# Eight of sixteen query chunks loaded early into idle memory, and the first twelve picks taken in groups of two

## The chip, the cores and the metric

The kernel runs on one core of a Trainium2 chip. The metric is the device time of one execution in microseconds (us), lower being better. A core has TensorE (matrix products, clock levels 1.2 and 2.4 GHz), VectorE (DVE in the profile), ScalarE (ACT), GpSimd (POOL, here only an issuer of DMAs), SyncE (SP, likewise) and 16 DMA engines.

## The reference, cut to what matters

A trunk of two layers over 256 tokens of width 1024, all in f32. Each layer is a token mixer followed by a retrieval layer over 16384 single-neuron experts:

```python
q = (h @ w_q).reshape(B, S, 8, 2, 128)                  # 1024 -> 2048 columns: 16 chunks of 128
sk = einsum('bshpd,hpnd->bshpn', q, sub_keys)           # per head two halves, 128 keys each
top_s, top_i = top_k(sk, 16)                            # 16 best of each half
# 256 sums of pairs, the 16 best of them: expert_idx and, by softmax, gates (8 heads x 16 = 128 picks a token)
act = gelu(einsum('tkd,td->tk', u[expert_idx], h), approximate=False)
y = einsum('tk,tkd->td', gates * act, v[expert_idx])
x = x + gate2 * y
```

Before it comes the mixer (input projection, two attention branches, branch products, output product `merged @ w_out`), and conditioning vectors are made from `c_act @ ada_w`, whose columns are multiplied on VectorE.

## The kernel before, in words

**Weights as chunks.** Every weight matrix comes as chunks of 128 columns, 128 x 1024 f32, 0.5 MB; a layer has 66, the last 16 (`M_WQ` + 0 to 15) those of `w_q`. SyncE loads them in order into the four places of `raw` (L466). ScalarE writes the high part of a chunk to `wsp` (L420, `act_high`), VectorE the rest (L427, `dve_low`), and TensorE multiplies both parts (`product`, 24 matmuls, L448). `wsp` has four places too. A place of `raw` is free for the next load when `split_done` says that its chunk is split. Splits run three chunks ahead of products (`AHEAD`): in step c of the query products VectorE splits chunk c+3.

**The query products.** In steps c = 0 to 15 TensorE makes chunk c, and after every second step the subkey scores of one head (L697). VectorE finds the best picks: `TOPK_WQ` lists in which step which part (0 to 3) of which unit is done. A unit is 16 picks of one token half (head u for units 0 to 7, the other 128 tokens for 8 to 15). Part 3 (for unit 0 also part 2, for eight picks) ends with the expert numbers, and `index_done` lets GpSimd gather.

**The picks.** There are 256 picks a layer. For pick n GpSimd gathers 128 rows of 8 KB (the expert's u and v, 1 MB in all, L1464) into one of the 14 places of a ring. VectorE makes the dot product with h (L1259, `pick_dots`), ScalarE the gelu (L886), VectorE multiplies by the gate (L1274, `pick_weights`), ScalarE writes a diagonal matrix with these numbers (L895, `pick_diag`), and TensorE adds the v rows to the output through it (L707, `add_pick`, 4 matmul records a pick). Then the place is free (`slot_done`). Dots, gelu, weights and diagonals go in groups of four picks (`GROUP_OF`). The first two groups lie inside the query products, placed by `DOTS_WQ`, `GATES_WQ`, `GELU_WQ`, `DIAG_WQ` and `PICKS_WQ`; the others follow them, each with a part of the top-k of the unit three ahead (`LOOK`). The dots read h by tokens from PSUM, which TensorE makes for the first half after step 7 and for the second after step 15 (`h2_by_tokens`, L680).

**The ring.** Places 0 to 7 lie in the large memory `big`, which holds attention data earlier in the layer and is idle by then; places 8 to 11 are the four places of `wsp`, free one by one once the last four query chunks are multiplied; places 12 and 13 lie over `hs`, the source of the products, and are free after the second `h2_by_tokens`. `SLOT_OF` gives the place of each pick: picks 12 and 13 have places 8 and 9, picks 18 to 21 have places 10 to 13, and from then on a place is used again every 14 picks. GpSimd issues the gathers strictly in the order of picks, each after `slot_done` of the pick that had its place; a gather that waits holds up all behind it.

Of the kernel before, what the change touches and what calls it, by code (L numbers as in the profile page):

```python
# [42 lines left out]
KD = D // P  # L43
T = 256
# [63 lines left out]
RING_BIG = RING - LATE  # L108
CYCLE = [0, 1, 2, 3, 8, 9, 4, 5, 6, 7, 10, 11, 12, 13]
SLOT_OF = list(range(RING_BIG)) + [r for n, r in sorted(  # L110
    (RING_BIG + CYCLE.index(r) + RING * t - (min(t, 4) if r in (8, 9) else 0), r)
    for r in range(RING) for t in range(SLOTS // RING + 2))][:SLOTS - RING_BIG]
USES = [[n for n in range(SLOTS) if SLOT_OF[n] == r] for r in range(RING)]
# [4 lines left out]
SHORT = [(n, n + 2) for n in range(SLOTS - PICKS, SLOTS - 2, 2)] + [(SLOTS - 2, SLOTS - 1), (SLOTS - 1, SLOTS)]  # L118
GROUP_OF = [(n, n + GROUP) for n in range(0, SLOTS - PICKS, GROUP)] + SHORT
GROUPS = len(GROUP_OF)  # L120
EARLY = SLOTS // TT + 16
SIG_STEPS = (21, 22, 23)
# [16 lines left out]
RU = 8  # L139
B_SQ = B_GT  # L140
B_ADA0 = B_SQ + 8 * T
B_H = B_Y
# [70 lines left out]
def build(nc, depth, consts, stream, ada, ada_pairs, subkeys, params, xT, cB, pos, final_g, pairs, outT):  # L213
    with ExitStack() as ctx:
# [70 lines left out]
        topk_done = sem("topk_done")  # L285
        index_done = sem("index_done")
        row_in = [sem(f"row_in{r}") for r in range(RING)]
        h2tok_done = sem("h2tok_done")
# [66 lines left out]
        def row(L, n):  # L355
            r = SLOT_OF[n]
            if r < RING_BIG:
                return col(r * ROW, ROW)
            r -= RING_BIG
            return late[:, nth(L, SPLITS, SPLITS + r) % W if r < W else r, :]  # L360
# [48 lines left out]

        def raw_landed(eng, L, n, i=0):  # L410

            n = nth(L, SPLITS, n, i, 4)
            eng.wait_ge(landed[n % RAW], (n // RAW + 1) * 16)

        def act_high(act, L, m, i=0):

            raw_landed(act, L, m, i)

            act.wait_ge(chunk_done, nth(L, SPLITS, m + 1, i, 4))
            nc.scalar.activation(split(L, m, 0, 0, CH), raw[:, nth(L, SPLITS, m) % RAW, :],  # L420
                                 ACT.Copy).then_inc(hi_done, 1)

        def dve_low(dve, L, m, i=0):


            dve.wait_ge(hi_done, nth(L, SPLITS, m + 1, i, 4))
            nc.vector.tensor_tensor(split(L, m, 1, 0, CH), raw[:, nth(L, SPLITS, m) % RAW, :],  # L427
                                    split(L, m, 0, 0, CH).bitcast(F32),
                                    ALU.subtract).then_inc(split_done, 1)
# [28 lines left out]
        def _(sp):  # L458
# [3 lines left out]

            def load(n, L, i, per):

                n = nth(L, SPLITS, n, i, per)
                sp.dma_start(raw[:, n % RAW, :], stream[n, :, :]).then_inc(landed[n % RAW], 16)  # L466

            def load_next(L, n, i=0, per=4):

                sp.wait_ge(split_done, nth(L, SPLITS, n - RAW + 1, i, per))  # L470
                load(n, L, i, per)

# [10 lines left out]
            load_first(3)  # L483
            load(0, 0, 0, 0)
            load_first(4)
            load_first(5)
            load(1, 0, 0, 0)
            load_first(6)
            load_first(7)
            load(2, 0, 0, 0)  # L490
            load(3, 0, 0, 0)
# [28 lines left out]
        def _(pe):  # L520
# [193 lines left out]
            for L in range(depth):  # L714
# [48 lines left out]
                for c in range(2, N_WQ):  # L763
                    by_features(L, M_WQ + c, E_WQ + c)
                    if c >= 4 and c % 2 == 0:
                        head_subkeys(L, c // 2 - 1)
                    if c == 7:
# [19 lines left out]
        def _(act):  # L787
# [114 lines left out]
            for L in range(depth):  # L902
# [75 lines left out]
                for c in range(N_WQ):  # L978
# [13 lines left out]
                    for g, step in enumerate(DIAG_WQ):  # L992
                        if step == c:
                            pick_diag(L, g)
                store_subkeys(L, 7)
                for g in range(GROUPS):
                    if g >= len(DIAG_WQ):
                        pick_gelu(L, g)
                        pick_diag(L, g)
                    if g == EARLY // GROUP - 2:  # L1000
# [3 lines left out]
                    if g == EARLY // GROUP + 4:  # L1004

                        act.wait_ge(x0_taken, L + 1)
                        nc_act.activation(col(B_SQT, KD * P).rearrange("p (k t) -> p k t", t=P),
                                          token_half(x[:, :], 0), ACT.Square).then_inc(sq0_done, 1)
                    if L + 1 < depth and GROUP_OF[g][1] == SLOTS - 6:
# [3 lines left out]
                        act_high(act, L + 1, 1)  # L1013
                    if g == EARLY // GROUP + 8:
# [4 lines left out]
                    if g % 4 == 0 and g // 4 + 1 < UNITS:  # L1019
                        pick_exp(L, g // 4 + 1)  # L1020
                act.preload_act_table_set("natural_log_exp_and_others")
# [11 lines left out]
        def _(dve):  # L1033
# [269 lines left out]
            for L in range(depth):  # L1303
# [62 lines left out]
                for c in range(N_WQ):  # L1366
                    if M_WQ + c + AHEAD < SPLITS:
                        dve_low(dve, L, M_WQ + c + AHEAD)
                    for n, step in enumerate(ADA_WQ):
                        if step == c:  # L1370
                            ada_next(L, ADA_OUT + N_OUT + n)
                    if c == DOTS_WQ[0]:
# [4 lines left out]
                    for g, step in enumerate(GATES_WQ):  # L1377
                        if step == c:
                            pick_weights(L, g)
                    for step, u, part in TOPK_WQ:  # L1380
# [8 lines left out]
                for u in range(UNITS):  # L1389
                    if u:  # L1390
                        unit_gates(L, u)
                    for q, g in enumerate(g for g in range(GROUPS) if GROUP_OF[g][0] // PICKS == u):
                        if g >= len(DOTS_WQ):
                            pick_dots(L, g)
                        if u + LOOK < UNITS:
# [5 lines left out]
                        if g == EARLY // GROUP + 2:  # L1401
# [4 lines left out]
                        if g == EARLY // GROUP + 10:  # L1406
                            dve.wait_ge(rms0_done, L + 1)
# [3 lines left out]
                        if L + 1 < depth:  # L1411
                            if u == ADA_UNIT:
                                ada_next(L, N_ADA - 4 + q)
# [21 lines left out]
        def _(pool):  # L1435
            g = nc.gpsimd
            for L in range(depth):
# [14 lines left out]
                def gather(n):  # L1452
# [3 lines left out]
                    if before >= 0:  # L1456
                        pool.wait_ge(slot_done, L * SLOTS + USES[r][before] + 1)
                    elif RING_BIG <= r < RING_BIG + W:

                        pool.wait_ge(chunk_done, (L + 1) * SPLITS + r - RING_BIG + 1)  # L1460
                    elif r >= RING_BIG + W:

# [84 lines left out]
```

## Time and profile before

| | |
|---|---|
| time, median of 3 runs | 1796.01 us (1795.46 to 1796.23) |
| profiled execution, its own time | 1796.63 us |
| its span in the profile | 1794.8 us |
| TensorE busy | 1485.2 us (83%) |
| VectorE busy | 1330.4 us (74%) |
| DMA moved | 663.24 MB, mean 370 GB/s |
| DMA rate in slices 8 to 20 and 27 to 39 of 40 | 421 or 422 GB/s |

Of the two stretches at 421 GB/s each is the pick stage of one layer; the slower slices ahead of each are the mixer and the query products. Busy time of TensorE is modelled for pipelined matmuls. The profiled execution is 0.6 us above the median.

### The profile page before, as it was taken

What the parts mean: (1) busy time and instruction counts of PE and PEld (TensorE: products, weight loads), DVE (VectorE), ACT (ScalarE), POOL (GpSimd) and SP (SyncE); (2) the same over time, 40 slices, a digit from 0 to 9 for tenths busy, and PEclk for the clock granted to TensorE, in tenths of its full rate; (3) what the DMA queues carried; (4) which work ended last, traced back from release to release, by engine and by line L of the source; (5) the groups of instructions that cost most, each with busy time, mean ns of one, the idle gap of its engine ahead of it and who ended that gap; (6) DMA issues with size and microseconds to landing.
All of it is one profiled execution on the core that took longest, in us unless ns stands there. A gap on an engine that the chain in (4) does not pass through costs nothing.

```text
span 1794.8 us, 17891 instructions
## 1 busy us (share of the span) xinstructions
PE 1485.2 (83%) x6040; PEld 886.1 (49%) x6040; DVE 1330.4 (74%) x3039; ACT 577.5 (32%) x1285; POOL 510.6 (28%) x556
## 2 busy tenths in 40 slices
PE   3999999877778787777799999997777778887787
PEld 2999896333233333333378998853333333333333
DVE  7898898776776777675579886986777676777554
ACT  3565542221222222221245664331222222221222
POOL 0000014433334343334200000243333333433430
PEclk8999999989989999999999999999898988989999
DMA  9877879999999999999967754999999999999995
GB/s 382 275 263 261 293 300 400 421 421 421 422 421 422 421 421 421 422 421 421 421 222 261 255 194 131 370 421 421 421 422 421 421 422 421 421 422 421 422 421 221
DMA packets 102619, 663.24 MB, mean 370 GB/s; under 512 B 11776, under 2 KB 11904, under 8 KB 31488
## 3 DMA queue, kind: packets, MB, share of 16 engines
q0 software_dynamic: 79488, 578.85, 78.6%
q1 hardware_dynamic: 23040, 83.26, 13.2%
q8 instruction: 48, 0.79, 0.2%
q14 instruction: 43, 0.35, 0.1%
HBM read 661.01 MB, written 1.05 MB: 369 GB/s over the span
## 4 chain that ended last, share of the span: by engine, by line
DMA 45%; PE 36%; DVE 13%; ACT 2%; issue 2%; SPq 1%; POOL 0%; DVEq 0%; ACTq 0%
DMA big<-pairs,big 24%; DMA late<-pairs,big 21%; PE yac L707 15%; PE acc L448 10%; PE pg L448 5%; DVE big L1259 2%; DVE wsp L427 1%; DVE late L1259 1%; DVE big L1079 1%; PE acc L601 1%; DVE big L1145 1%; PE acc L574 1%; DVE big L1144 1%; ACT big L895 1%; DMA big<-ada 1%
## 5 line engine op out<-in xcount | busy, mean ns | idle before, releaser
L707 PE MATMUL yac<-big 128*128 128x512 f32 x1216 | 605.2, 646 | 190.0 <-ACT big L895 190.0
L707 PEld LDWEIGHTS yac<-big 128*128 128x128 f32 x1216 | 240.7, 204 | 533.8 <-issue 273.9
L1464 POOL DMA_INDIRECT big<-pairs,big x304 | 289.6, 953 | 599.1 <-PE yac L707 492.3
L707 PE MATMUL yac<-late,big 128*128 128x512 f32 x832 | 401.0, 624 | 58.0 <-ACT big L895 58.0
L707 PEld LDWEIGHTS yac<-late,big 128*128 128x128 f32 x832 | 164.0, 201 | 285.0 <-issue 198.1
L1464 POOL DMA_INDIRECT late<-pairs,big x208 | 199.4, 959 | 275.9 <-PE yac L707 248.1
L1259 DVE CUSTOM_DVE_ANT_0 big<-big,acc 128x1024 f32<-128x1024 f32 x148 | 179.9, 1220 | 113.4 <-DMA big<-pairs,big 113.1
L448 PE MATMUL acc<-hs,wsp 128*128 128x256 f32 x2016 | 260.1, 287 | 3.6 <-DVE wsp L427 3.6
L886 ACT ACTIVATE big<-big 128x4 f32<-128x4 f32 (+1 forms) x138 | 28.3, 205 | 709.6 <-DVE big L1259 709.6
L448 PEld LDWEIGHTS acc<-hs,wsp 128*128 128x128 f32 x2016 | 247.3, 192 | 10.7 <-issue 9.9
L1259 DVE CUSTOM_DVE_ANT_0 big<-big,pg 128x1024 f32<-128x1024 f32 x156 | 187.4, 1219 | 78.0 <-DMA big<-pairs,big 77.5
L895 ACT ACTIVATE big<-con,big 128x128 f32<-128x128 f32 x512 | 164.6, 390 | 227.3 <-DVE big L1274 226.8
L1259 DVE CUSTOM_DVE_ANT_0 late<-late,acc 128x1024 f32<-128x1024 f32 x108 | 131.2, 1220 | 87.0 <-DMA late<-pairs,big 86.7
L420 ACT ACTIVATE wsp<-raw 128x1024 fp32r<-128x1024 f32 x132 | 138.8, 1056 | 117.6 <-PE acc L448 58.6
L427 DVE TENSOR_TENSOR wsp<-raw,wsp 128x1024 fp32r<-128x1024 f32 x132 | 160.8, 1222 | 20.9 <-ACT wsp L420 19.6
L1259 DVE CUSTOM_DVE_ANT_0 late<-late,pg 128x1024 f32<-128x1024 f32 x100 | 120.7, 1219 | 60.6 <-DMA late<-pairs,big 60.5
L1443 POOL DMA_DIRECT2D big<-ada_pairs x40 | 21.4, 536 | 368.8 <-DVE big L1079 336.2
L1079 DVE CUSTOM_DVE_ANT_0 big<-big 128x1024 f32<-128x1024 f32 x96 | 116.4, 1220 | 13.1 <-DMA big<-ada_pairs 8.6
L448 PE MATMUL pg<-hs,wsp 128*128 128x256 f32 x768 | 96.6, 286 | 5.9 <-DVE hs L1073 5.8
L448 PEld LDWEIGHTS pg<-hs,wsp 128*128 128x128 f32 x768 | 93.7, 191 | 7.3 <-issue 6.8
L1144 DVE MAX8 big<-big 128x8 f32<-128x128 f32 (+1 forms) x192 | 64.9, 338 | 5.1 <-DVE big L1386 0.4
L1145 DVE FIND_INDEX8 big<-big 128x8 uint32<-128x128 f32 (+1 forms) x192 | 63.3, 330 | 0.0
(137 smaller groups left out, 1018.6 us busy)
## 6 DMA issues: line engine op xcount, KB each, us to landing
raw<-stream SPq DMA_DIRECT2D x132, 512.0 KB, 4.5
big<-ada_pairs POOLq DMA_DIRECT2D x40, 1024.0 KB, 7.2
big<-ada SPq DMA_DIRECT2D x16, 512.0 KB, 13.7
big<-pairs,big POOLq DMA_INDIRECT x304, 21.5
late<-pairs,big POOLq DMA_INDIRECT x208, 22.0
big<-subkeys SPq DMA_DIRECT2D x2, 1024.0 KB, 13.6
x<-xT SPq DMA_DIRECT2D x1, 1024.0 KB, 10.1
con<-consts SPq DMA_DIRECT2D x1, 706.0 KB, 4.6
```

What stands on the lines that cost most here:

```text
L420: nc.scalar.activation(split(L, m, 0, 0, CH), raw[:, nth(L, SPLITS, m) % RAW, :], ACT.Copy).then_inc(hi_done, 1)
L427: nc.vector.tensor_tensor(split(L, m, 1, 0, CH), raw[:, nth(L, SPLITS, m) % RAW, :], split(L, m, 0, 0, CH).bitcast(F32), ALU.subtract).the ...
L448: mm = pe.matmul(out, split(L, m, a, k * P, (k + 1) * P), hs[:, b, k * T:(k + 1) * T], start=(k == k0 and n == 0), stop=(k == k1 - 1 and n ...
L707: mm = pe.matmul(yac[:, 2 * t + w, :], diag(n), row(L, n)[:, D + w * 512:D + (w + 1) * 512], start=(n % (SLOTS // TT) == 0), stop=(n % (SL ...
L886: nc_act.activation(col(Q_ACT + n, end - n), col(Q_DOT + n, end - n), ACT.Gelu).then_inc(gelu_done, 1)
L895: nc_act.activation(diag(n), ident, ACT.Copy, scale=col(Q_ACT + n)).then_inc(diag_done, 1)
L1079: return v.tensor_tensor_reduce(w, w, cact, 1.0, 0.0, ALU.mult, ALU.add, out)
L1144: d.link(v.max(best, values))
L1145: return v.max_index(index, best, values)
L1259: ins = v.tensor_tensor_reduce(row(L, n)[:, 0:D], row(L, n)[:, 0:D], h2, 1.0, 0.0, ALU.mult, ALU.add, col(Q_DOT + n))
L1443: pool.dma_start(adab(a % SA, AP * CH), ada_pairs[n // AP, :, :]).then_inc(ada_in[a // AP % AB], 16)
L1464: g.indirect_dma_start(row(L, n), None, pairs, bass.IndirectOffsetOnAxis(ap=col(Q_IDX + n).bitcast(U32), axis=0)).then_inc(row_in[SLOT_OF[ ...
```

## The change

SyncE loads query chunks 4 to 11 not through `raw` but into eight pieces of `big` that are idle then (`PARK_AT`). It issues these eight loads back to back as soon as chunk 0 of the query is split (in step 5 of the output products) and the output products' source is made; chunk 12 follows at once into `raw`, which now sees 58 chunks a layer (`streamed`). ScalarE and VectorE split chunks 4 to 11 from where they lie. The pieces lie inside places of the ring. So the first gather into such a place waits until its chunks are split: with the places' new order (`BIG_PLACES`), pick 2 for chunk 4, pick 3 for chunk 5, pick 4 for chunk 7, pick 5 for chunk 9, pick 6 for chunk 10, pick 7 for chunk 11; picks 0 and 1 wait for none.

The first twelve picks go in six groups of two. Their dots lie in steps 5 to 10 (before, groups of four in steps 8 and 10), weights one step later, gelu and diagonals two, the additions on TensorE three (steps 8 to 13; before, 11 and 13). h by tokens is made after step 5, the exponentials of unit 0 move from step 6 to 4. On VectorE the parts 2 and 3 of unit 1 move from steps 5 and 6 to 9 and 10, unit 2 to steps 13 to 15. The ring's order becomes: picks 8 to 15 use places 0 to 7 again, pick 16 and 17 places 0 and 1, 18 and 19 places 8 and 9, 20 and 21 places 2 and 3, 22 and 23 places 10 and 11, 24 to 27 places 4 to 7, 28 and 29 places 12 and 13; from then on every 14 picks. The core of the diff:

```diff
-TOPK_WQ = ((1, 0, 0), (1, 0, 1), (1, 0, 2), (2, 0, 3), (4, 1, 0), (4, 1, 1), (5, 1, 2), (6, 1, 3),
-           (9, 2, 0), (9, 2, 1), (11, 2, 2), (11, 2, 3))
-DOTS_WQ = (8, 10)
-GATES_WQ = (9, 11)
-GELU_WQ = (9, 11)
-DIAG_WQ = (10, 12)
-PICKS_WQ = (11, 13)
+TOPK_WQ = ((1, 0, 0), (1, 0, 1), (1, 0, 2), (2, 0, 3), (4, 1, 0), (4, 1, 1), (9, 1, 2), (10, 1, 3),
+           (13, 2, 0), (14, 2, 1), (14, 2, 2), (15, 2, 3))
+H2TOK_WQ = 5
+EARLY_PICKS = 12
+DOTS_WQ = (5, 6, 7, 8, 9, 10)
+GATES_WQ = tuple(c + 1 for c in DOTS_WQ)
+GELU_WQ = tuple(c + 2 for c in DOTS_WQ)
+PICKS_WQ = tuple(c + 3 for c in DOTS_WQ)
-EXP_WQ = 6
+EXP_WQ = 4
...
-CYCLE = [0, 1, 2, 3, 8, 9, 4, 5, 6, 7, 10, 11, 12, 13]
+CYCLE = [0, 1, 8, 9, 2, 3, 10, 11, 4, 5, 6, 7, 12, 13]
+SLOT_OF = (list(range(RING_BIG)) * 2 + CYCLE * (SLOTS // RING))[:SLOTS]
...
+BIG_PLACES = (2, 4, 5, 3, 0, 1, 6, 7)
+PARK_AT = (5 * ROW + CH, 3 * ROW + CH, 0, CH, ROW, ROW + CH, 6 * ROW, 7 * ROW)
+PARKED = len(PARK_AT)
+M_PARK = M_WQ + 4
+STREAMED = SPLITS - PARKED
...
+        def chunk_raw(L, m):
+
+            if parked(m):
+                return col(PARK_AT[m - M_PARK], CH)
+            return raw[:, streamed(L, m) % RAW, :]
...
                 for n in range(RAW, SPLITS):
+                    if n == M_PARK:
+
+                        sp.wait_ge(src_done, nth(L, 4 * KD, 3 * KD))
+                        sp.wait_ge(split_done, nth(L, SPLITS, M_WQ + 1))
+                        for j in range(PARKED):
+                            load_parked(L, j)
+                    if parked(n):
+                        continue
                     load_next(L, n)
...
-                    elif RING_BIG <= r < RING_BIG + W:
+                    elif r < RING_BIG:
+
+                        inside = [j for j, at in enumerate(PARK_AT) if at // ROW == BIG_PLACES[r]]
+                        if inside:
+                            pool.wait_ge(split_done, nth(L, SPLITS, M_PARK + inside[-1] + 1))
+                    elif r < RING_BIG + W:
```

In the loop after the query products, the top-k parts 0, 1 and 2 of unit 3, which VectorE made after the dots of picks 0, 4 and 8, now come directly behind each other, since the dots of picks 0 to 11 are done; the dots of picks 12 to 15 come after them.

## Rows read from the trace of the kernel before

**Rows 1.** The page: busy share of the 16 DMA engines in 40 slices

```profile
DMA  9877879999999999999967754999999999999995
```

**Rows 2.** The page: the chain that ended last, by engine

```profile
DMA 45%; PE 36%; DVE 13%; ACT 2%; issue 2%; SPq 1%; POOL 0%; DVEq 0%; ACTq 0%
```

**Rows 3.** Windows: us, busy of each engine, PEclk, DMA share, GB/s

```profile
225.00:230.00 5.00, 5.00 (x40) 4.83 (x38) 5.00 (x10) 1.73 (x3) 0.00 (x0) 0.93 0.01 3
240.00:310.00 70.00, 66.73 (x436) 54.32 (x434) 60.87 (x167) 25.19 (x51) 25.56 (x25) 1.00 0.98 393
310.00:893.00 583.00, 459.19 (x975) 191.33 (x976) 403.90 (x988) 132.77 (x359) 219.53 (x233) 0.94 1.01 421
384.00:386.00 2.00, 2.00 (x3) 0.78 (x3) 1.91 (x4) 0.43 (x2) 0.00 (x0) 0.50 1.03 430
```

**Rows 4.** Timeline of GpSimd: start us, us, what it issued, idle before

```profile
213.77 0.53 POOL L1443 DMA_DIRECT2D big<-ada_pairs  x1 [6.77 <-DVE big L1079]
...
239.76 1.72 POOL L1464 DMA_INDIRECT big<-pairs,big  x1 [7.51 <-DVE big L1197]
...
272.06 0.94 POOL L1464 DMA_INDIRECT big<-pairs,big  x1 [21.82 <-PE yac L707]
...
305.07 0.94 POOL L1464 DMA_INDIRECT big<-pairs,big  x1 [0.85 <-PE yac L707]
...
1116.75 1.72 POOL L1464 DMA_INDIRECT big<-pairs,big  x1 [81.29 <-DVE big L1197]
```

**Rows 5.** Landing of gathers issued at 1150.54, 239.76, 308.50, 1187.00, in turn

```profile
DMA to landing us min/median/max: 5.6/5.6/5.6
...
DMA to landing us min/median/max: 7.2/7.2/7.2
...
DMA to landing us min/median/max: 12.4/12.4/12.4
...
DMA to landing us min/median/max: 10.5/10.5/10.5
```

**Rows 6.** Timeline of VectorE around the query products of layer 0

```profile
211.12 1.22 DVE L427 TENSOR_TENSOR wsp<-raw,wsp 128x1024 fp32r<-128x1024 f32 x1
...
229.05 1.22 DVE L1079 CUSTOM_DVE_ANT_0 big<-big 128x1024 f32<-128x1024 f32 x1
...
250.16 1.23 DVE L427 TENSOR_TENSOR wsp<-raw,wsp 128x1024 fp32r<-128x1024 f32 x1
...
251.30 0.42 DVE L1166 TENSOR_TENSOR big<-big 128x256 f32<-128x256 f32 x1
...
261.13 1.22 DVE L1259 CUSTOM_DVE_ANT_0 big<-big,pg 128x1024 f32<-128x1024 f32 x1
...
302.16 0.16 DVE L1274 TENSOR_TENSOR big<-big 128x4 f32<-128x4 f32 x1 [6.64 <-ACT big L886]
...
309.80 0.16 DVE L1274 TENSOR_TENSOR big<-big 128x4 f32<-128x4 f32 x1
```

**Rows 7.** Tile raw, layer 0: idle time ahead, us, times

```profile
  DMA raw<-stream: 7.4, 4
```

**Rows 8.** Chain in the query products: start us, us, what

```profile
249.82 2.87 PE acc L448 x24
252.69 3.57 PE pg L680 x32
...
259.14 0.89 PE yac L697 x8
...
269.56 6.87 PE yac L707 x16
```

**Rows 9.** Timeline of TensorE: start us, us, what, idle before

```profile
298.03 3.74 PE L680 MATMUL acc<-con,hs 128*128 128x128 f32 x32
302.81 7.13 PE L707 MATMUL yac<-big 128*128 128x512 f32 x16 [1.04 <-ACT big L895]
...
383.61 6.62 PE L707 MATMUL yac<-big 128*128 128x512 f32 x8 [2.99 <-ACT big L895]
```

More of the change, by code:

```diff
@@ L118 @@
 SHORT = [(n, n + 2) for n in range(SLOTS - PICKS, SLOTS - 2, 2)] + [(SLOTS - 2, SLOTS - 1), (SLOTS - 1, SLOTS)]
-GROUP_OF = [(n, n + GROUP) for n in range(0, SLOTS - PICKS, GROUP)] + SHORT
+GROUP_OF = [(n, n + 2) for n in range(0, EARLY_PICKS, 2)] + [
+    (n, n + GROUP) for n in range(EARLY_PICKS, SLOTS - PICKS, GROUP)] + SHORT
 GROUPS = len(GROUP_OF)
+GROUP_AT = {lo: g for g, (lo, hi) in enumerate(GROUP_OF)}
 EARLY = SLOTS // TT + 16
@@ L170 @@
 assert B_SMALL + 184 <= B_ADA
+assert PARK_AT[0] >= B_MG and PARK_AT[1] >= B_SQ + KD * T and PARK_AT[1] + CH <= B_H
+assert PARK_AT[5] + CH <= B_GT and RING_BIG * ROW <= B_QP
 assert B_MG + 14 * CH <= B_CACT and B_ADA0 + 2 * CH <= B_Y and B_CACT + D <= B_ADA and 2 * CH == ROW
@@ L286, in build @@
         index_done = sem("index_done")
+        parked_in = [sem(f"parked_in{j}") for j in range(PARKED)]
         row_in = [sem(f"row_in{r}") for r in range(RING)]
@@ L357, in row @@
             if r < RING_BIG:
-                return col(r * ROW, ROW)
+                return col(BIG_PLACES[r] * ROW, ROW)
             r -= RING_BIG
@@ L408, in token_half, with parked, streamed, raw_landed @@
             return tensor.rearrange("p (k t) -> p k t", t=T)[:, k0:k1, t * P:(t + 1) * P]
-        def raw_landed(eng, L, n, i=0):
-            n = nth(L, SPLITS, n, i, 4)
-            eng.wait_ge(landed[n % RAW], (n // RAW + 1) * 16)
+        def parked(m):
+            return M_PARK <= m < M_PARK + PARKED
+        def streamed(L, m):
+            return L * STREAMED + m - (PARKED if m >= M_PARK else 0)
+        def chunk_raw(L, m):
+            if parked(m):
+                return col(PARK_AT[m - M_PARK], CH)
+            return raw[:, streamed(L, m) % RAW, :]
+        def raw_landed(eng, L, m):
+            if parked(m):
+                eng.wait_ge(parked_in[m - M_PARK], (L + 1) * 16)
+            else:
+                n = streamed(L, m)
+                eng.wait_ge(landed[n % RAW], (n // RAW + 1) * 16)
         def act_high(act, L, m, i=0):
[L417 to L421, printed above, removed]
+            m += 4 * i
+            raw_landed(act, L, m)
+            act.wait_ge(chunk_done, nth(L, SPLITS, m + 1))
+            nc.scalar.activation(split(L, m, 0, 0, CH), chunk_raw(L, m), ACT.Copy).then_inc(hi_done, 1)
         def dve_low(dve, L, m, i=0):
-            dve.wait_ge(hi_done, nth(L, SPLITS, m + 1, i, 4))
-            nc.vector.tensor_tensor(split(L, m, 1, 0, CH), raw[:, nth(L, SPLITS, m) % RAW, :],
+            m += 4 * i
+            dve.wait_ge(hi_done, nth(L, SPLITS, m + 1))
+            nc.vector.tensor_tensor(split(L, m, 1, 0, CH), chunk_raw(L, m),
                                     split(L, m, 0, 0, CH).bitcast(F32),
@@ L461, in _, with load, load_next, load_parked @@
             sp.dma_start(cact, cB).then_inc(c_in, 16)
[L463 to L471, printed above, removed]
+            def load(L, m):
+                n = streamed(L, m)
+                sp.dma_start(raw[:, n % RAW, :], stream[nth(L, SPLITS, m), :, :]).then_inc(landed[n % RAW], 16)
+            def load_next(L, m):
+                before = m - RAW
+                if before < M_PARK + PARKED <= m:
+                    before -= PARKED
+                sp.wait_ge(split_done, nth(L, SPLITS, before + 1))
+                load(L, m)
+            def load_parked(L, j):
+                sp.dma_start(col(PARK_AT[j], CH), stream[nth(L, SPLITS, M_PARK + j), :, :]).then_inc(parked_in[j], 16)
             def load_first(k):
@@ L483, in _ @@
             load_first(3)
-            load(0, 0, 0, 0)
+            load(0, 0)
             load_first(4)
             load_first(5)
-            load(1, 0, 0, 0)
+            load(0, 1)
             load_first(6)
             load_first(7)
-            load(2, 0, 0, 0)
-            load(3, 0, 0, 0)
+            load(0, 2)
+            load(0, 3)
             sp.dma_start(fg[:, :], final_g).then_inc(gain_in, 16)
@@ L766, in _ @@
                         head_subkeys(L, c // 2 - 1)
-                    if c == 7:
+                    if c == H2TOK_WQ:
                         h2_by_tokens(0)
@@ L991, in _ @@
                             pick_gelu(L, g)
-                    for g, step in enumerate(DIAG_WQ):
-                        if step == c:
                             pick_diag(L, g)
@@ L1018, in _ @@
                         inverse_root(0, P).then_inc(rms0_done, 1)
-                    if g % 4 == 0 and g // 4 + 1 < UNITS:
-                        pick_exp(L, g // 4 + 1)
+                    if GROUP_OF[g][0] % PICKS == 0 and GROUP_OF[g][0] // PICKS + 1 < UNITS:
+                        pick_exp(L, GROUP_OF[g][0] // PICKS + 1)
                 act.preload_act_table_set("natural_log_exp_and_others")
@@ L1371, in _ @@
                             ada_next(L, ADA_OUT + N_OUT + n)
+                    for g, step in enumerate(GATES_WQ):
+                        if step == c:
+                            pick_weights(L, g)
                     if c == DOTS_WQ[0]:
@@ L1376, in _ @@
                             pick_dots(L, g)
-                    for g, step in enumerate(GATES_WQ):
-                        if step == c:
-                            pick_weights(L, g)
                     for step, u, part in TOPK_WQ:
@@ L1391, in _ @@
                         unit_gates(L, u)
-                    for q, g in enumerate(g for g in range(GROUPS) if GROUP_OF[g][0] // PICKS == u):
+                    for g in (g for g in range(GROUPS) if GROUP_OF[g][0] // PICKS == u):
+                        q, offset = divmod(GROUP_OF[g][0] % PICKS, GROUP)
                         if g >= len(DOTS_WQ):
                             pick_dots(L, g)
-                        if u + LOOK < UNITS:
+                        if u + LOOK < UNITS and offset == 0:
                             if q == 0 and u + LOOK < 8:
@@ L1400, in _ @@
                             pick_weights(L, g)
[L1401 removed]
+                        if g == GROUP_AT[EARLY + 8]:
                             dve.wait_ge(y0T_done, L + 1)
@@ L1411, in _ @@
                         if L + 1 < depth:
-                            if u == ADA_UNIT:
+                            if u == ADA_UNIT and offset == 0:
                                 ada_next(L, N_ADA - 4 + q)
```

15 lines of the change are left out of this document (6 added, 9 removed).

## The prediction, made before the changed kernel was run

> **What bounds the kernel now.** Start with the DMA shares by slice [rows 1]: nines almost everywhere, 4 to 8 in the mixers. The chain that ended last gives DMA the largest share [rows 2]. The windows say why: in layer 0's pick stage, 310 to 893 us, DMA moves 421 GB/s at a share of 1.01, nothing idle [rows 3]. A gather is 1.049 MB, so 2.49 us at that rate, and 256 of them 637 us a layer. In this stage only the landing of a late gather counts: whatever lands pick 24 earlier moves the end by as much, and the rest of the layer follows at 2.49 us a pick. So I measure both kernels at the landing of pick 24 (the first one late enough; see below). Before, GpSimd issued it at 308.50 and it landed 12.4 later, at 320.9, in layer 0; in layer 1 at 1187.00 plus 10.5, at 1197.5 [rows 5].
>
> Ahead of that the stream is thinner: 393 GB/s over 240 to 310 [rows 3], that is 27.5 MB, of which nine are chunks of 0.524 MB (query 9 to 15 and the next layer's first two). GpSimd issues pick 0 at 239.76 and pick 7 some ten us later, and then stands 21.82 us, until pick 0 has been added and its place is free, at 272.06 [rows 4]. ScalarE also waits 7.4 us for chunks behind gathers in the same DMA engines [rows 7]. Both is what the change touches.
>
> **The parked loads.** They are issued when chunk 0 of the query is split, in step 5 of the output products: the split starts at 211.12 and takes 1.22 us [rows 6]. Nine chunks (4 to 12) are 4.7 MB, 11.2 us at 421 GB/s. The cover is the norm ahead of the query: 225 to 230 moves 3 GB/s [rows 3]. The pair of conditioning columns issued at 213.77 [rows 4] shares the engines; at half the rate its 1 MB takes 5 us in place of 2.5, and VectorE wants it at 229.05 [rows 6], 15 us after issue. Cost: nothing; without the idle norm it would be up to 11 us a layer. The gain: six chunks (9 to 14) leave the stretch after 240, 7.5 us of DMA time a layer, and ScalarE's 7.4 us of waiting go. Chunk 15 waits for split 3 and is loaded before 240 too, worth another 1.2. But these are worth something only if gathers fill the time.
>
> **The new waits on GpSimd.** Pick 5's place holds chunks 8 and 9, pick 6's chunk 10, pick 7's chunk 11. Chunk 9 is split in step 6, chunk 10 in step 7, chunk 11 in step 8, and GpSimd issues in order, so everything behind pick 5 waits with it. I follow VectorE, in layer 0's time. Up to the split of chunk 8 at 250.16 its order is as before; a split takes 1.14 (250.16 to 251.30) [rows 6], a dot (1.22 busy, overlapping likewise) the same 1.14, the gates of a unit about 0.5.
>
> - Step 5: split 8, gates, dots 0 and 1 to 254.0. h by tokens comes 5.2 us earlier on TensorE (product 5 ends at 243.9, plus 3.57 [rows 8]: 247.5) and is ready. Step 6: split 9 to 255.2; GpSimd issues some 0.27 later (semaphore and start), at 255.45.
> - The queue has then run nearly dry (picks 0 to 4 land by 257). The price of a gather into a dry queue is 5.6 (layer 1's pick 8) to 7.2 us (layer 0's pick 0, whose issue took 0.78 longer than usual, so 6.4) [rows 4, 5]; I take 6.0, the middle of 5.6 and 6.4. Pick 5 lands at 261.45. VectorE has done dots 2, 3, 4 and split 10 by 260.2: idle 1.2, and 0.3 before it for a gelu.
> - Step 8: split 11 to 263.7, so pick 7 is issued at 264.0 and lands at 270.0. In between VectorE wants the gelu of picks 4 and 5, which stands on ScalarE behind the store of product 9. TensorE reaches that after product 8 and one head (2.87 and 0.89) and two additions (6.87 for four, so 3.44) [rows 8]: product 9 ends near 264.2, gelu near 265.05. Idle 1.3, then dot 6 to 266.3 and idle 3.7 for pick 7.
> - Step 9: split 12, weights, pick 8 (issued right after 7, 2.5 later in landing), idle 0.1; pick 9, idle 1.4. In layer 0 the next layer's first chunk is loaded just then, 1.25 more.
> - After that VectorE has no stop: picks 10 to 15 have landed before their turn, and product work runs ahead. TensorE ends its queries and the second h by tokens near 306 (before, 301.8 [rows 9], now with four more picks).
>
> New idle time of VectorE: 8.0 us, in layer 0 9.25. What it replaces: before, VectorE stood 6.64 us until 302.16, behind ScalarE, and 0.21 besides; then it had the weights of picks 12 to 15 at 309.80 [rows 6]. The order of dots and top-k changes, the sum of its work doesn't, save three more weight instructions (0.24). So the weights of picks 12 to 15 come at 309.80 - 6.85 + 9.25 + 0.24 = 312.4 in layer 0, and at 311.2 in layer 0's time in layer 1 (1188.2; layer 1 issues its first gather 876.99 later, at 1116.75 [rows 4]).
>
> **The ring behind it.** Places 12 and 13 no longer serve picks 20 and 21 but 28 and 29, and pick 24 has the place of pick 12, not that of pick 10. By then pick 23 is issued (it needs product 15, near 301) and lands near 310. Pick 24 needs the addition of pick 12: weights to TensorE 0.65 (302.16 to 302.81 [rows 6, 9]), start of an addition to GpSimd's issue 2.3 (302.81 to 305.07 [rows 9, 4]). And TensorE has then stood some 7 us. After 2.99 us of idling, at 383.61, its eight records took 6.62 us [rows 9], against some 3.6, at a granted clock of 0.50, so 1.2 GHz [rows 3]: 1.5 more for each pick. I take that, 2.3 + 1.5 = 3.8. Pick 24: 312.4 + 0.65 + 3.8 = 316.9, dry queue, 6.0 more: lands at 322.9 against 320.9. Layer 1: 1188.2 + 0.65 + 3.8 + 6.0 = 1198.7 against 1197.5. From there picks 25 on have freed places at 1.7 to 3.3 us each, and 28 and 29 need none, so the DMA is full again. Sum: +2.0 and +1.2, 3.2 us.
>
> Tails: ScalarE waits for pick 243's addition in place of 249's ahead of the next layer's splits. Both layers end on the last landings, equal in order: nothing.
>
> **The sum.** 1796.63 (the profiled execution) + 3.2 = 1799.8; against the median, 1796.01, 1799.2. I say 1799. A measurement of this kernel can tell about 0.2%, 3.6 us, from no change; the forecast lies just inside. Its own range: the three dry-queue landings (5, 7, 24) at 5.6 and a full clock (3.8 down to 2.3) give -1.2 - 1.5 a layer, so 1794; landings at 7.2 give +3.6 a layer, so 1806.
>
> A rule that speaks about the price: the Trainium skill, "DMA: Bandwidth & Descriptors", section on the anatomy of one DMA on the gpsimd path, fits 2.0 us plus bytes over 436 GB/s, 4.4 us for 1 MB. No gather of the rows landed that fast (5.6 at least). With it the sum would fall by 1.6 for each of six landings, 9.6 us, to an estimated 1790.
>
> **The rivals.** *A: the gathers keep VectorE fed, faster.* If landings in this stretch are short, or TensorE's additions early enough, the 8 us of new idle time shrink. Without any, weights 12 to 15 would be ready near 303, but TensorE is busy to 306; pick 24 would be issued near 308.5 and land at 314.2, 6.7 earlier: 1796 - 13.4 = 1783. It decides from 3.4 us less idle time a layer on (that is 3.2 + 3.6 over two layers). For it: the 7.5 us of chunks gone, ScalarE's waits gone, the first place free near 260.5 in place of 272. Against it: pick 7 can't be issued before split 11, which is behind dot 5, which waits for split 9.
>
> *B: a dry queue costs as the first gather of a layer, slower.* One mechanism: 7.2 us at picks 5, 7 and 24 in both layers, 1.2 more each, 7.2 in all: 1806. It decides from 6.1 us on. For it: both layers' pick 0 came first into an empty queue, as these do. Against it: the 0.78 us longer issue.
>
> *C: the parking stands in the way of the output products.* SyncE's nine loads come at once, conditioning columns behind them; if these came later than 229.05, each us would count twice. 1800 to 1805; 10 us of room speak against it.
>
> **Chances.** Forecast's own case (within 1794 to 1803) 0.50, A 0.25, B 0.20, C 0.05. The own case lies 0.38 within 0.2% (1792.4 to 1799.6) and 0.12 above it; A is 0.24 faster and 0.01 within; B gives 0.01 within, C nothing. So faster 0.24, same 0.40, slower 0.36. The range from 1786 to 1806 leaves out the far end of A and of B.
>
> **What the profile after would show.** GpSimd's issues of picks 5, 6, 7 standing after the splits of chunks 9, 10 and 11 (near 255.5, 259, 264); VectorE idle some 1 and 4 us for picks 5 and 7; no wait of ScalarE for chunks in the query products; a hole in the DMA of some 8 us before pick 24, issued near 317, landing near 323. TensorE idle 306 to 313, then at 1.2 GHz. The prediction fails if the landings of picks 5 and 7 are clearly under 5.6 us, if GpSimd's waits don't follow the splits, or if the DMA is full through 310 to 320.

## The result, and the profile after

The changed kernel takes 1801.52 us (median of 10 runs), the kernel before 1796.24 in the runs beside it: ratio 1.0033 with an interval of 1.0023 to 1.0043. One of the ten executions of the kernel before took 6829 us and has no part in the ratio; ratios, here and below, are taken over all executions and can differ from the quotient of two medians (here 1.0029). The time lies inside the forecast's own range (1794 to 1803), but 0.33% is "slower by over 0.2%" (given a chance of 0.36) and not "within 0.2%" (given 0.40): 5.3 us came where 3.2 had been summed. The profiled execution took 1801.98 us, its span is 1800.2.

The page of the kernel after, DMA share by slice and the chain by engine; they answer to [rows 1, 2]:

```profile
span 1800.2 us, 17903 instructions
...
DMA  9777889999999999999967755889999999999995
...
DMA 48%; PE 33%; DVE 15%; ACT 2%; issue 2%; SPq 1%; POOL 0%; DVEq 0%; ACTq 0%; POOLq 0%
```

In layer 1 the two slices behind the mixer (26 and 27 of 40) fell from 9 to 8; in layer 0 a slice of 45 us hides the loss. In the chain DMA has gained three points and VectorE two, and TensorE has lost three. The windows of the kernel after, with the columns of [rows 3] (310 to 320 and 320 to 330 had 421 GB/s before; the columns end with TensorE's granted clock, the DMA share and GB/s):

```profile
240.00:310.00 70.00, 67.08 (x443) 55.19 (x441) 59.06 (x160) 25.74 (x52) 23.71 (x24) 1.00 0.91 364
310.00:320.00 10.00, 6.08 (x8) 2.61 (x9) 9.65 (x30) 1.69 (x6) 0.94 (x1) 0.66 0.28 95
320.00:330.00 10.00, 10.00 (x25) 4.39 (x24) 8.91 (x24) 5.73 (x13) 6.56 (x7) 1.00 0.96 362
...
225.00:230.00 5.00, 5.00 (x36) 5.00 (x36) 5.00 (x11) 1.87 (x5) 0.00 (x0) 0.79 1.02 416
```

The parked chunks have filled the empty 225 to 230 window, 3 GB/s before [rows 3], 416 now. The price stands in 310 to 320: 95 GB/s, and TensorE's granted clock at 0.66, a mixture of its two levels. GpSimd's timeline of the kernel after shows where the hole comes from (picks 0 and 4 to 8, then 23 to 26; compare [rows 4]):

```profile
240.60 1.72 POOL L1510 DMA_INDIRECT big<-pairs,big  x1 [7.88 <-DVE big L1237]
...
247.94 0.94 POOL L1510 DMA_INDIRECT big<-pairs,big  x1 [1.81 <-DVE wsp L454]
256.37 0.94 POOL L1510 DMA_INDIRECT big<-pairs,big  x1 [7.50 <-DVE wsp L454]
259.86 0.94 POOL L1510 DMA_INDIRECT big<-pairs,big  x1 [2.55 <-DVE wsp L454]
264.69 0.94 POOL L1510 DMA_INDIRECT big<-pairs,big  x1 [3.90 <-DVE wsp L454]
265.94 0.94 POOL L1510 DMA_INDIRECT big<-pairs,big  x1 [0.30 <-issue]
...
302.62 0.94 POOL L1510 DMA_INDIRECT late<-pairs,big  x1 [2.83 <-PE acc L475]
317.98 0.94 POOL L1510 DMA_INDIRECT big<-pairs,big  x1 [14.42 <-PE yac L749]
320.55 0.94 POOL L1510 DMA_INDIRECT big<-pairs,big  x1 [1.63 <-PE yac L749]
322.26 0.94 POOL L1510 DMA_INDIRECT big<-pairs,big  x1 [0.78 <-PE yac L749]
```

The releaser "DVE wsp L454" is a split: picks 5, 6 and 7 wait for the splits of chunks 9, 10 and 11. The 21.82 us stop of [rows 4] is gone, and one of 14.42 us has come ahead of pick 24. How long the gathers issued at 256.37, 264.69, 317.98 and 322.26 took to land, in turn (as [rows 5]):

```profile
DMA to landing us min/median/max: 5.7/5.7/5.7
...
DMA to landing us min/median/max: 5.8/5.8/5.8
...
DMA to landing us min/median/max: 5.6/5.6/5.6
...
DMA to landing us min/median/max: 7.6/7.6/7.6
```

VectorE's timeline of the kernel after (as [rows 6]): four of its six new stops, and the weights of picks 12 to 15.

```profile
229.53 1.22 DVE L1119 CUSTOM_DVE_ANT_0 big<-big 128x1024 f32<-128x1024 f32 x1
...
262.06 1.22 DVE L1299 CUSTOM_DVE_ANT_0 big<-big,pg 128x1024 f32<-128x1024 f32 x1 [1.04 <-DMA big<-pairs,big]
...
265.81 0.16 DVE L1314 TENSOR_TENSOR big<-big 128x2 f32<-128x2 f32 x1 [1.39 <-ACT big L928]
...
270.48 1.22 DVE L1299 CUSTOM_DVE_ANT_0 big<-big,pg 128x1024 f32<-128x1024 f32 x1 [3.37 <-DMA big<-pairs,big]
...
283.39 1.22 DVE L1299 CUSTOM_DVE_ANT_0 big<-big,pg 128x1024 f32<-128x1024 f32 x1 [1.08 <-DMA big<-pairs,big]
...
313.27 0.16 DVE L1314 TENSOR_TENSOR big<-big 128x4 f32<-128x4 f32 x1
```

And TensorE's timeline of the kernel after from the second h by tokens on (as [rows 9]): it stands 6.37 us, and picks 12 to 17 then take 13.21.

```profile
303.81 3.74 PE L722 MATMUL acc<-con,hs 128*128 128x128 f32 x32
313.93 13.21 PE L749 MATMUL yac<-big 128*128 128x512 f32 x24 [6.37 <-ACT big L937]
```

Issue plus time to landing gives the kernel's pace. In layer 0 pick 24 lands at 323.6 (before, 320.9 [rows 5]), pick 25 at 326.2, pick 26 at 329.9 (before, 325.9), and only from there on every 2.5 us. So the loss is 2.6 us at pick 24 and 3.9 at pick 26; 0.84 us of each is there already at the first gather, issued at 240.60 and not at 239.76 [rows 4]. In layer 1 they land at 1201.3 and 1207.8, against 1197.5 and 1202.4, of which 2.04 us is inherited: its first gather is issued at 1118.79, not 1116.75 [rows 4]. Layer 1's own loss is 1.8 at pick 24 and 3.4 at pick 26. The last dot product is 4.14 us later than before, the end of the span 5.4.

### The profile page after: what moved, and what is told of

Same layout as the page of the kernel before. It is cut to its first block, busy times and chain, and to the rows that moved or that the text cites. A ratio compares the mean times of both kernels' runs of the same rounds, so it can differ in the third digit from the quotient of the medians.

```text
span 1800.2 us, 17903 instructions
## 1 busy us (share of the span) xinstructions
PE 1478.1 (82%) x6040; PEld 881.6 (49%) x6040; DVE 1332.3 (74%) x3045; ACT 577.9 (32%) x1291; POOL 509.7 (28%) x556
## 4 chain that ended last, share of the span: by engine, by line
DMA 48%; PE 33%; DVE 15%; ACT 2%; issue 2%; SPq 1%; POOL 0%; DVEq 0%; ACTq 0%; POOLq 0%
DMA big<-pairs,big 25%; DMA late<-pairs,big 22%; PE yac L749 13%; PE acc L475 9%; PE pg L475 5%; DVE big L1299 2%; DVE wsp L454 2%; DVE big L1185 2%; DVE big L1119 1%; DVE big L1184 1%; DVE late L1299 1%; PE acc L643 1%; PE acc L616 1%; ACT big L937 1%; DMA big<-ada 1%
## 5 line engine op out<-in xcount | busy, mean ns | idle before, releaser
L749 PE MATMUL yac<-big 128*128 128x512 f32 x1232 | 597.7, 633 | 147.2 <-ACT big L937 147.1
L1510 POOL DMA_INDIRECT big<-pairs,big x308 | 294.9, 957 | 564.1 <-PE yac L749 432.3
L1510 POOL DMA_INDIRECT late<-pairs,big x204 | 193.2, 947 | 315.9 <-PE yac L749 298.6
L1299 DVE CUSTOM_DVE_ANT_0 big<-big,pg 128x1024 f32<-128x1024 f32 x160 | 192.6, 1219 | 97.2 <-DMA big<-pairs,big 96.7
L475 PEld LDWEIGHTS acc<-hs,wsp 128*128 128x128 f32 x2016 | 246.4, 191 | 10.6 <-issue 9.8
L1299 DVE CUSTOM_DVE_ANT_0 late<-late,pg 128x1024 f32<-128x1024 f32 x96 | 115.8, 1219 | 56.0 <-DMA late<-pairs,big 55.8
L447 ACT ACTIVATE wsp<-raw 128x1024 fp32r<-128x1024 f32 x116 | 121.9, 1055 | 105.5 <-PE acc L475 58.6
L454 DVE TENSOR_TENSOR wsp<-raw,wsp 128x1024 fp32r<-128x1024 f32 x116 | 141.3, 1220 | 19.1 <-ACT wsp L447 18.6
```

The lines of the kernel that those rows point to most:

```text
L447: nc.scalar.activation(split(L, m, 0, 0, CH), chunk_raw(L, m), ACT.Copy).then_inc(hi_done, 1)
L454: nc.vector.tensor_tensor(split(L, m, 1, 0, CH), chunk_raw(L, m), split(L, m, 0, 0, CH).bitcast(F32), ALU.subtract).then_inc(split_done, 1)
L475: mm = pe.matmul(out, split(L, m, a, k * P, (k + 1) * P), hs[:, b, k * T:(k + 1) * T], start=(k == k0 and n == 0), stop=(k == k1 - 1 and n ...
L749: mm = pe.matmul(yac[:, 2 * t + w, :], diag(n), row(L, n)[:, D + w * 512:D + (w + 1) * 512], start=(n % (SLOTS // TT) == 0), stop=(n % (SL ...
L1299: ins = v.tensor_tensor_reduce(row(L, n)[:, 0:D], row(L, n)[:, 0:D], h2, 1.0, 0.0, ALU.mult, ALU.add, col(Q_DOT + n))
L1510: g.indirect_dma_start(row(L, n), None, pairs, bass.IndirectOffsetOnAxis(ap=col(Q_IDX + n).bitcast(U32), axis=0)).then_inc(row_in[SLOT_OF[ ...
```

## The experiments

All are compared with the kernel before, which ran on the same chip in alternating rounds; its medians were 1796.8 to 1797.4. A time "under after" is the difference of two ratios, taken of 1797 us. The edits are to the changed kernel. "After" is the changed kernel itself, 1.0033.

**1. Places 12 and 13 given back to the early picks.** Picks 24 and 25 use them, as picks 20 and 21 did before; they need no addition, only the second h by tokens.

```diff
-CYCLE = [0, 1, 8, 9, 2, 3, 10, 11, 4, 5, 6, 7, 12, 13]
+CYCLE = [0, 1, 8, 9, 2, 3, 10, 11, 12, 13, 4, 5, 6, 7]
```

> The changed kernel with one line of the ring's order changed: places 12 and 13, free after the second h by tokens near 308 us, serve picks 24 and 25 (not 28 and 29), and places 4 to 7 serve picks 26 to 29. Theory (what costs is that pick 24's place is pick 12's): pick 24 is issued near 308 instead of 318 and lands near 316.7, right behind pick 23; pick 26 now waits for pick 12 and lands near 323.6 instead of 329.9. That is 6 us less in each layer: 1789 us, against 1801.5 for the changed kernel and 1796.2 for the one before. Rival (VectorE's chain is the bound, and places only pass the hole on by two picks): 1796 to 1801. Rival (the cost lies in the small groups or the parked loads): 1801 as measured.

Measured: 1791.52 us, ratio 0.9974 (0.9965 to 0.9984), 0.59% under after, some 10.6 us. GpSimd's timeline of this kernel, picks 24 and 26, and then its window 310 to 320:

```profile
308.08 0.94 POOL L1510 DMA_INDIRECT late<-pairs,big  x1 [4.08 <-PE acc L722]
...
317.66 0.94 POOL L1510 DMA_INDIRECT big<-pairs,big  x1 [7.41 <-PE yac L749]
```

```profile
310.00:320.00 10.00, 6.21 (x11) 2.84 (x12) 9.62 (x31) 1.69 (x6) 1.81 (x3) 0.66 0.81 318
```

Two gathers now lie in the hole (318 GB/s in place of 95). Pick 24 lands at 316.6, pick 26 at 323.4, 6.4 us before after's. The expected 1789 was a little low; both rivals (1796 and more) fall. The order of the places alone turns a change that gains into one that loses.

**2. Four parked chunks in place of eight.** Chunks 8 to 15 come through `raw` as before; picks 5 to 7 have no split to wait for.

```diff
-PARK_AT = (5 * ROW + CH, 3 * ROW + CH, 0, CH, ROW, ROW + CH, 6 * ROW, 7 * ROW)
+PARK_AT = (5 * ROW + CH, 3 * ROW + CH, 0, CH)
```

> The changed kernel with only four chunks parked (4 to 7); chunks 8 to 15 go through the raw buffer. So picks 5, 6 and 7 wait for no split. Theory: they are issued near 248 to 251 us and pick 7 lands near 266 or 267 instead of 270.5, VectorE's idle time for picks 5, 7, 9 and 11 (1.0, 3.4, 1.3 and 1.1 us) goes, the weights of picks 12 to 15 come some 5 us earlier, and TensorE adds pick 12 near 308.6 instead of 313.9, with no long stop before it. Pick 24 lands 6 to 7 us earlier in each layer: about 1788 us. Rival (the landings don't matter, the ring's order alone makes the hole): 1799 to 1801. Rival (fewer parked chunks give the contention back): chunks 12 to 15 delay the gathers, 1794 to 1798.

Measured: 1802.99 us, 1.0034 (1.0022 to 1.0045), no better than after. The waits of picks 5 to 7 on splits are gone, and the time is not. Pick 7's issue and its landing in this kernel, and VectorE's stop for it:

```profile
250.97 1.36 POOL L1510 DMA_INDIRECT big<-pairs,big  x1 [0.30 <-issue]
```

```profile
DMA to landing us min/median/max: 18.5/18.5/18.5
```

```profile
269.47 1.22 DVE L1299 CUSTOM_DVE_ANT_0 big<-big,pg 128x1024 f32<-128x1024 f32 x1 [2.06 <-DMA big<-pairs,big]
```

It is issued 13.7 us earlier than in after and lands at 269.5 against 270.5, with pick 0 issued 0.7 us earlier in this execution. Picks 4 to 7 land 3.3 to 3.8 us apart and not 2.5: chunks of 0.524 MB, issued from 251.54 on, land after 8.0 to 9.2 us, ahead of gathers that were issued before them. VectorE's stops stay too: behind the first gather they add up to 7.5 us in layer 0, in after to 8.5. My expectation was wrong: the waits on splits had taken the place of this contention at about the same price.

**3. The parked loads alone.** Groups of four, steps of top-k, dots and additions, and the order of places as before; the eight parked loads and the waits on them as in after.

```diff
-EARLY_PICKS = 12
-DOTS_WQ = (5, 6, 7, 8, 9, 10)
+EARLY_PICKS = 0
+DOTS_WQ = (8, 10)
...
-CYCLE = [0, 1, 8, 9, 2, 3, 10, 11, 4, 5, 6, 7, 12, 13]
+CYCLE = [0, 1, 2, 3, 8, 9, 4, 5, 6, 7, 10, 11, 12, 13]
```

> The parked loads alone: eight chunks parked and the waits of picks 2 to 7 on the splits kept, but groups of four, steps, top-k schedule and the ring's order of the kernel before. Theory (parking itself gains, the early groups and the ring lose it): picks 0 to 7 land by 271 us; the first place is free near 272 us as before, pick 8 lands near 278 instead of 280, and the DMA has six chunks fewer, so pick 24 lands near 317.6 instead of 320.9: 3.3 us less in each layer, 1789.5 us. Rival (parking costs by itself, by the waits on the splits or by its place in the output products): 1797 to 1801. Rival (the chunks' transfers were hidden anyway): 1796.

Measured: 1797.36 us, 1.0001 (0.9993 to 1.001): nothing. Two rows of its GpSimd timeline, picks 7 and 8:

```profile
262.82 0.94 POOL L1515 DMA_INDIRECT big<-pairs,big  x1 [0.30 <-issue]
273.03 0.94 POOL L1515 DMA_INDIRECT big<-pairs,big  x1 [9.27 <-PE yac L752]
```

Without chunks in the way the gathers of picks 0 to 7 are done by 270.3, and then the queue is empty, since no place is free before 273.03. The stream is full again from 310 on (421 GB/s), with pick 24 at 321.6 (before, 320.9; the first gather is 1.0 us later here). The chunks' transfers had filled time that nothing else could use. The rival at 1796 holds.

**4. TensorE kept at work over its stop.** Six matmuls of constants, whose result is overwritten unused, behind the second h by tokens.

```diff
                 h2_by_tokens(1)
+                pe.wait_ge(sk_taken, nth(L, 8, 8))
+                for _ in range(6):
+                    pe.matmul(yac[:, 2, :], ident, con[:, 0:512], start=True, stop=True)
```

> The changed kernel with six extra 128x512 matmuls on TensorE after the second h by tokens, into a part of PSUM that is not in use then (its later sums start anew): some 5 us of work in the stop of 6.4 us ahead of pick 12, and nothing else. It measures what the clock costs there. Theory (TensorE falls to 1.2 GHz in the stop, and picks 12 to 17 take 13.2 us in place of 10.6): pick 24 is issued 1.3 to 1.5 us earlier and pick 26 up to 2.6, so 1.5 to 2.6 us less in each layer, 1796 to 1798.5 us, against 1801.5. Rival (the clock doesn't matter, since picks 24 to 27 are 2.5 us apart in the DMA anyway): 1801. Rival (the extra work ends after the diagonals of pick 12 are ready and delays it): 1802 to 1804.

Measured: 1799.55 us, 1.0012 (1.0003 to 1.0021), 0.21% or some 3.8 us under after. TensorE's timeline of this kernel; in 310 to 320 its granted clock is 1.00:

```profile
306.88 5.32 PE L820 MATMUL yac<-con 128*128 128x512 f32 x12
313.33 10.57 PE L749 MATMUL yac<-big 128*128 128x512 f32 x24 [1.12 <-ACT big L940]
```

Picks 12 to 17 take 10.57 us in place of 13.21. From the start of the additions to the issue of pick 24 it is 2.25 us (313.33 to 315.58) in place of 4.05 (313.93 to 317.98): 1.8 us at pick 24. In layer 1 it lands 3.9 us earlier (1197.4), of which 1.65 us is an earlier first gather. So it is some 4 us in both layers.

**5. Dots of picks 12 to 15 ahead of the top-k parts.** VectorE makes them first, then part 0 of unit 3, the weights, then parts 1 to 3 (in after, parts 0 to 2 first).

```diff
...
+                        if u == 0 and g == len(DOTS_WQ):
+                            scores_in(L, LOOK)
+                            topk_part(L, LOOK, 0)
+                            pick_weights(L, g)
+                            for part in range(1, 4):
+                                topk_part(L, LOOK, part)
+                            continue
```

> The changed kernel with one reordering on VectorE: after the query products the dots of picks 12 to 15 come first, then one part of unit 3's top-k, the weights, and the other three parts (before: three parts, dots, one part, weights). Parking, groups and ring as changed. Theory (the hole is made by the time at which pick 12 can be added, whatever made it late): the weights come near 308 us instead of 312.8, TensorE goes on near 308.6 with about 1 us of stop and at full clock, pick 24 is issued near 311 and lands behind pick 23, near 316.7 instead of 323.6: about 7 us less in each layer, 1787 us. Rival (the early part of the schedule is the bound, not this point): 1798 to 1801.

Measured: 1792.96 us, 0.9976 (0.9967 to 0.9986), 0.57% under after. TensorE's timeline of this kernel:

```profile
303.36 3.74 PE L722 MATMUL acc<-con,hs 128*128 128x128 f32 x32
308.14 7.13 PE L749 MATMUL yac<-big 128*128 128x512 f32 x16 [1.04 <-ACT big L937]
322.71 6.68 PE L749 MATMUL yac<-big 128*128 128x512 f32 x8 [7.44 <-ACT big L937]
```

The additions of picks 12 to 15 come 5.8 us earlier and at the full clock, pick 24 is issued at 310.39 and lands at 317.1. The stop moves behind them: picks 16 and 17 are late now (7.44 us), and pick 30, which has a place of theirs, is issued at 326.76 and lands at 334.9, only 4.9 us before after's. So the gain over after was some 10 us and not the 14 expected.

**6. Experiments 1 and 5 together.** The diffs are theirs.

> Both single edits that took some 9 us off the changed kernel, together: places 12 and 13 for picks 24 and 25, and on VectorE the dots of picks 12 to 15 first after the query products. Theory (both shorten the same hole, so they don't add): picks 24 and 25 land right behind 23, near 316.6 and 319, picks 26 to 29 find their places free near 311 to 317 and follow without a hole, pick 30 needs pick 16 (issued near 326.8, landing near 332.4, 0.8 late). Pick 30 lands near 332.5 instead of 334.1 with the ring alone and 335.0 with the order alone: 1.5 to 2 us a layer less than the ring alone, 1788 us. Rival (the hole was all, nothing left): 1791.5, as the ring alone. Rival (the two gains add): 1783.

Measured: 1792.91 us, 0.997 (0.9959 to 0.9982). Both fill the same hole and don't add. What is left is the stop that experiment 5 makes, ahead of pick 30 in this kernel:

```profile
327.56 0.94 POOL L1519 DMA_INDIRECT big<-pairs,big  x1 [10.28 <-PE yac L749]
```

**7. Experiment 1 without parked loads.**

```diff
-PARKED = len(PARK_AT)
+PARKED = 0
...
```

> The version with places 12 and 13 for picks 24 and 25, and with no chunk parked: all query chunks go through the raw buffer as before, no gather waits for a split; the groups of two stay. It says what the parking is worth under the early groups. Theory (the chunks' transfers come between the first gathers, so that pick 7 lands near 272.7 as before instead of 270.3, and ScalarE waits for chunks): the dots of picks 6 to 11 and all of VectorE behind them come 2.5 to 3 us later, pick 26 too: 5 to 6 us more than the ring alone, 1797 us. Rival (the waits on the splits cost as much as the chunks' transfers did, as four parked chunks gave the same time as eight): 1791.5.

Measured: 1796.88 us, 0.9998 (0.9989 to 1.0007), 0.24% or some 4.3 us more than experiment 1. Pick 7's landing and pick 26's issue in this kernel:

```profile
DMA to landing us min/median/max: 22.6/22.6/22.6
```

```profile
318.50 0.94 POOL L1510 DMA_INDIRECT big<-pairs,big  x1 [9.52 <-PE yac L749]
```

Pick 7 is issued at 249.13 and lands at 271.7; picks 24 and 25 land at 317.7 and 320.3, some 1.1 us later than in experiment 1, though the first gather is issued 1.3 us earlier here (239.59 and not 240.87). So parking is worth some 4 us under early groups (the intervals 0.9965 to 0.9984 and 0.9989 to 1.0007 don't touch) and nothing under late ones (experiment 3).

**8. Experiments 1 and 4 together.**

> The changed kernel with both edits: the order of the places as in the kernel of the first experiment (picks 24 and 25 use places 12 and 13, which need no addition) and the six extra matmuls into a buffer that is overwritten, which keep TensorE's granted clock at 1.00 over the stop before pick 12. Theory (the hole before pick 24, and the slow additions at 1.2 GHz behind it, are separate terms): with the reordered ring alone picks 12 to 17 took 12.18 us and pick 26 was issued at 317.66; with the clock kept they take 10.6 and pick 26 is issued about 1 to 1.5 us earlier, landing into the dry queue 1 to 1.5 us earlier, in each layer. So 2 to 3 us faster than that kernel: 0.9974 x 1797.3 = 1792.6, less 2.5 = 1790, ratio to before 0.996. Rival (with picks 24 and 25 in flight the clock is hidden behind their landing): no difference from the reordered ring alone, 0.9974.

Measured: 1789.72 us, 0.9966 (0.9952 to 0.9979). In the profiled execution pick 26 is issued at 316.07 and lands at 322.3, 1.1 us before experiment 1's, and the last dot is 3.6 us earlier (the stage began 0.4 earlier). The ratios differ by 0.0008, less than their intervals. So the traces speak for the theory, and the times alone don't decide. Its ratio is the lowest of the ten kernels, though its interval overlaps those of experiments 1, 5 and 6; it beats the kernel before by some 6 us.

## Why the prediction came out as it did

Up to the landing of pick 24 the mechanism is the predicted one. What a restart costs behind its first landing was left out, so the sum was too small, and it came as near as it did partly by luck: the two layers had lost 7.3 us at pick 26 (3.9 and 3.4), and 3.2 us of it came back by the last dot for reasons that I had not foreseen, 1.2 of them by luck with TensorE's clock.

- **Parked loads cost nothing: right.** VectorE's conditioning columns start at 229.53 against 229.05 [rows 6] without waiting for their transfer, and the output products keep their pace: ScalarE splits 0.48 us later than before already at 209, ahead of the parked loads, and the rest of the 0.84 us by which the first gather is later comes in the first two query products (5.73 us in place of 5.37, at a mean granted clock of 0.70 and 0.73). The transfer itself slowed down more than said: the pair issued at 213.44 took 9.2 us to land (before, 5.7), the last parked chunk, issued at 216.46, landed at 232.45. ScalarE has no wait for chunks in the query products.
- **The waits on splits: right in place and size.** Picks 5, 6, 7 were issued at 256.4, 259.9, 264.7, where 255.45, 259 and 264.0 had been said. With the 0.84 us by which the stage began later, each fits within 0.2. VectorE's stops are 1.04, 1.39, 3.37, 0.38, 1.25 and 1.08, 8.5 us against 9.25, in layer 1 7.7 against 8.0. The weights of picks 12 to 15 came at 313.27, said 312.4; the later start is the difference.
- **Dry queue: right, a little high.** 5.5 to 5.8 us for picks 5, 6, 7 and 24 of both layers, which came into an empty or nearly empty queue; 6.0 taken. The 4.4 us estimated by the fit in the Trainium skill, "DMA: Bandwidth & Descriptors", section on the anatomy of one DMA, was not reached here either; by it the kernel would have been faster than before.
- **Pick 24: right.** Issued at 317.98 and landed at 323.6 (said 316.9 and 322.9). TensorE's clock fell as said, and from an addition's start to the issue it took 4.05 us against 3.8. Experiment 4 shows that it is the clock. Against the kernel before it is 2.6 and 1.8 us a layer where 2.0 and 1.2 had been said. Pick 23 had been placed near 310 and landed at 314.2; nothing hung on it.
- **"From there picks 25 on have freed places at 1.7 to 3.3 us each ... so the DMA is full again": this step failed.** A restart costs more than its first landing. Pick 26, issued 4.3 us after pick 24, landed 6.3 us after it, 1.3 more than a full stream gives; in layer 1 it was 1.6 more. So 3.9 and 3.4 us a layer had gathered at pick 26 where 2.0 and 1.2 had been taken at pick 24. Nothing but gathers was in flight, and the engines were not idle, as the window of the kernel after from 325 to 329 says (share 0.99, but 344 GB/s):

```profile
325.00:329.00 4.00, 4.00 (x10) 1.73 (x10) 3.80 (x13) 1.37 (x5) 2.86 (x4) 1.00 0.99 344
```

  The last long wait for a place in each layer of the ten kernels (for pick 8, 24, 26 or 30) tells the same: behind the first landing the next two together come 0.8 to 1.8 us later than at the steady distance in 18 of 20 cases (0.2 in layer 0 of experiment 5, 0.5 in layer 1 of experiment 6); the gap is 3.9 us between picks 24 and 25 of experiment 4 (321.2, 325.1), 3.8 between 26 and 27 of experiment 7 (324.0, 327.8). It stood already in the kernel before, at layer 1's picks 8 and 9 (1156.1, 1159.5), where I had looked only at the first. What makes the transfers slow there is open.
- **"Whatever lands pick 24 earlier moves the end by as much": not quite so.** Layer 0's 3.9 us are 3.25 at its last dot and 2.04 at layer 1's first gather, and layer 1's own 3.4 are 2.1 at its last dot; 4.14 in all. Inside the pick stages single landings come up to 3.6 us apart in a full stream too, 8 or 9 times a layer in both kernels; behind pick 32 their excess over 2.49 adds up to 7.5 and 8.8 us before and 6.6 and 7.3 after. This is about what comes back there; its cause is open. Between the layers it is TensorE's clock. The windows of the kernel before, then of the kernel after, from the start of layer 1's input products into its first query products, the same 1462 matmul records (columns of [rows 3]):

```profile
913.85:1104.91 191.06, 183.81 (x1462) 174.65 (x1463) 159.24 (x265) 110.79 (x198) 7.39 (x14) 0.98 0.66 224
```

```profile
917.10:1106.93 189.83, 182.40 (x1462) 172.13 (x1463) 158.75 (x264) 110.86 (x198) 7.39 (x14) 1.00 0.71 247
```

  In the kernel before the granted clock fell to 0.50 twice (0.50 in 915.3 to 918.5, a mean of 0.83 in 1095 to 1105, the second time around a stop of 2.16 us ahead of the query products); in the kernel after it stayed at 1.00 around the same stop. From layer 0's last dot to layer 1's first gather it took 212.3 to 212.7 us in the three profiled executions whose clock stayed at 1.00 there (after, experiments 1 and 6) and 213.0 to 215.4 in the other seven, of which experiments 4 and 5 have the same parked loads. So these 1.2 us are luck of the execution.
- **"Both layers end on the last landings, equal in order: nothing": not so in the profiled execution.** From the start of the last dot to the end of the span it is 15.64 us, before 14.42. The second output store takes 3.2 us to land in place of 2.0. It did so in every kernel with the new groups (after and the seven experiments that have them), and not in experiment 3, which has the old groups and the parked loads. What makes it is open; it was not tried.
- **Rival A** said that the stops for picks 5 to 7 shrink and the change gains. It fell: the stops stayed, as the argument against it had said. What the kernel would take without them isn't shown, since experiment 2 only exchanged the waits on splits for contention. Experiment 5 keeps these stops and still takes 10 us off: what decides is how late pick 24's place comes free and whether anything is in flight meanwhile. With that mended, the change gives 4.7 us (0.26%, experiment 1), and 6.1 with the clock kept (0.34%, experiment 8). **Rival B** fell: 5.6 us and not 7.2 for a dry landing. **Rival C** named 1800 to 1805, and 1801.5 lies in that range, but not by its mechanism: the conditioning columns waited for nothing.

## What to carry to other kernels

In a ring of buffers issued strictly in order, follow each place to the work that frees it: what a reordered ring costs is read at the first pick whose place hangs on late work, and the places that are free earliest belong there. When a stop empties a queue, price the landings behind the first too, until they come at the steady distance (here 1.3 and 1.6 us more in the two layers); and if the engine that frees the places has stood as well, take its rows at the lower clock. Moving transfers out of a stretch is worth something only if others are ready to take their time: it gave nothing in experiment 3, and some 4 us in experiment 1 as compared with 7.

## What the runs showed of the hardware beyond that

- Chunk loads from SyncE overtake gathers from GpSimd: in experiment 2 they land 8.0 to 9.2 us after issue while pick 7's gather, issued just ahead of the first of them, needs 18.5; the first, issued at 251.54, is there at 260.0, ahead of pick 5, issued at 248.48. This agrees with the Trainium skill, "DMA: Bandwidth & Descriptors", section "SWDGE vs HWDGE vs iDMA", which says that an engine goes round between the queues of the two kinds.
- Six matmuls of 128x512 on constants (twelve records, 5.32 us) in what was a stop of 6.37 us kept the granted clock at 1.00, and the next six picks took 10.57 us in place of 13.21.
